# A hybrid attention decoder step on eight cores: the last key tile filled up, loads and semaphores regrouped

**Profile.** How to read it: one execution, slowest core, us unless ns; L and a number is a source line. 1 busy time by engine, 2 the same in 40 slices (tenths; PEclk the granted TensorE clock), 3 DMA queues, 4 the chain that set the end, 5 groups by cost and what they waited for, 6 DMA issues and landing times.

```text
span 431.7 us, 8945 instructions; the slowest of 8 cores (424.3 to 431.7 us)
## 1 busy us (share of the span) xinstructions
PE 416.0 (96%) x3738; PEld 386.8 (90%) x3738; DVE 184.9 (43%) x484; ACT 154.1 (36%) x354; POOL 36.9 (9%) x55
## 2 busy tenths in 40 slices
PE   6899997999999899999999999999999999999993
PEld 6899996999997676778988999999999999999993
DVE  3995686434425465549766423312111100101363
ACT  4666544454524432476556330131111110101042
POOL 1020160000003140000000000020000000000111
PEclk8999998999999999999999999999999999999998
DMA  7994065162247845995333399999999999999001
GB/s 195 303 268 136 2 159 136 35 150 52 74 103 197 286 111 162 228 194 148 99 99 102 104 287 328 320 329 322 328 330 324 336 301 342 332 335 274 7 2 50
DMA packets 27104, 85.16 MB, mean 197 GB/s; under 512 B 3944, under 2 KB 7788, under 8 KB 26616
## 3 DMA queue, kind: packets, MB, share of 16 engines
q1 hardware_dynamic: 26392, 83.14, 65.7%
q0 software_dynamic: 384, 1.18, 1.0%
q10 hardware_dynamic: 288, 0.27, 0.2%
HBM read 82.42 MB, written 5.43 MB: 203 GB/s over the span
## 4 chain that ended last, share of the span: by engine, by line
PE 86%; DMA 8%; DVE 3%; SPq 1%; issue 0%; ACT 0%; POOLq 0%; DVEq 0%
PE bank L667 25%; PE bank L972 20%; PE bank L995 13%; PE bank L949 7%; PE bank L654 4%; DMA win_v<-win_v 3%; PE bank L960 3%; PE bank L849 3%; PE bank L881 3%; DMA w<-w_first 3%; DMA w_lat<-w_lat 2%; PE bank L1002 1%; PE bank L860 1%; PE bank L715 1%; DVE w_lo L1256 1%; PE bank L818 1%
## 5 line engine op out<-in xcount | busy, mean ns | idle before, releaser
L972 PE MATMUL bank<-xg,ring 128*128 128x132 f32 x576 | 65.5, 276 | 0.0
L972 PEld LDWEIGHTS bank<-xg,ring 128*128 128x128 f32 x576 | 65.1, 190 | 0.0
L995 PE MATMUL bank<-act,ring 128*128 128x132 f32 x512 | 57.8, 276 | 0.0
L995 PEld LDWEIGHTS bank<-act,ring 128*128 128x128 f32 x512 | 57.7, 190 | 0.0
L667 PE MATMUL bank<-w_hi,x_hi 128*128 128x256 f32 (+1 forms) x224 | 41.9, 290 | 0.0
L667 PE MATMUL bank<-w_lo,x_hi 128*128 128x256 f32 (+1 forms) x224 | 40.3, 282 | 0.0
L667 PE MATMUL bank<-w_hi,x_lo 128*128 128x256 f32 (+1 forms) x224 | 40.2, 281 | 0.0
L667 PEld LDWEIGHTS bank<-w_hi,x_hi 128*128 128x128 f32 x224 | 33.4, 195 | 0.5 <-issue 0.2
L1160 ACT ACTIVATE x_sq<-x_own 128x132 f32<-128x132 f32 x16 | 5.0, 313 | 79.4 <-DVE x_own L1591 53.4
L667 PEld LDWEIGHTS bank<-w_lo,x_hi 128*128 128x128 f32 x224 | 33.0, 192 | 0.0
L667 PEld LDWEIGHTS bank<-w_hi,x_lo 128*128 128x128 f32 x224 | 32.7, 190 | 0.0
(11 more groups left out here) (324 smaller groups left out, 635.4 us busy)
## 6 DMA issues: line engine op xcount, KB each, us to landing
ring<-w_up SPq DMA_DIRECT2D x32, 512.0 KB, 19.9
ring<-w_down SPq DMA_DIRECT2D x32, 512.0 KB, 19.6
ring<-w_gate SPq DMA_DIRECT2D x16, 512.0 KB, 4.3
x<-xt SPq DMA_DIRECT2D x8, 512.0 KB, 10.8
w<-w_first SPq DMA_DIRECT2D x16, 256.0 KB, 9.9
ring<-w_merge SPq DMA_DIRECT2D x8, 512.0 KB, 11.2
ring<-w_out SPq DMA_DIRECT2D x8, 512.0 KB, 16.4
ring<-w_ple_gate SPq DMA_DIRECT2D x8, 512.0 KB, 19.1
```

The costliest lines, as they stand in the source:

```text
L972: last = pe.matmul(out[:, :TOK], w[:, k, :], x[:, k, :], start=k == 0, stop=k == KD - 1)
L995: last = pe.matmul(out[:, :TOK], w[:, k, :], m.act[:, f, :], start=f == 0, stop=f == N_UP - 1)
```

**Timings so far.**

- median of 3 executions: 436.68 us (434.01 to 438.76)
- the profiled execution: 433.72 us
- its span, slowest core (core 3): 431.7 us (all cores 424.3 to 431.7)
- PE / DVE / ACT / POOL busy: 416.0 / 184.9 / 154.1 / 36.9 us
- chain that ended last: PE 86%, DMA 8%, DVE 3%
- granted clock, by core: 0.984 to 0.992
- TensorE waits before 260 us on core 3: w_first 2.9 us, w_lat_hi 2.1 us, win_v 1.3 us
- TensorE waits for w_first / win_v on core 5: 2.1 us / 0.2 us
- TensorE waits for w_first / win_v on core 0: 1.0 us / none
- value product of 128 columns, f32, 128 or 64 rows: 273 ns
- ACT copy of 64x128 of the last key tile, 8 of them: from 257 ns

**Reference program.**

```python
qa, ka, va, qn, qpe, ckv, kpe, ga, gb = in_projection(rms_norm(xp, g_mix[i]), pos_p, w_in[i], ...)
o_a = combine_patterns([dilated_attn_prompt(qa, ka, va, w, d) for w, d in A_PATTERNS])
o_b = mla_prompt(qn, qpe, ckv, kpe, w_uk[i], w_uv[i])
xp = finish_layer(xp, o_a, o_b, ga, gb, ...)
...
k_ext = jnp.concatenate([cache_win_k[i], ka], axis=1)    # sample rows
v_ext = jnp.concatenate([cache_win_v[i], va], axis=1)
o_a = combine_patterns([dilated_attn_sample(qa, k_ext, v_ext, w, d) for w, d in A_PATTERNS])
```

**Change tried.** The warm-up is 24 fp32r products of 132 columns instead of 12 f32 products of 128. The load of the second own block is issued ahead of that of the third kv block. The cached values of the window (win_v) get their own semaphore: win_score waits for the cached keys alone and win_value for the values. The sum of squares of tile 0 is computed after two of the eight blocks of w_lat_lo, not after all. For the local heads the columns 704 to 767 of the three probability buffers are set to zero once each, and the turns, their copies and the value products then take six whole tiles.

```diff
-WARM_UP = 12
+WARM_UP = 24
@@ Memory
+        self.warm = Room(nc, expand_at, x_at)("warm", [P, TOK], F32R)
@@ load_and_store
-    for read, n in (("kv", 2), ("own", 1), ("own", 2), ("kv", 3), ("own", 3)):
+    for read, n in (("own", 1), ("kv", 2), ("own", 2), ("kv", 3), ("own", 3)):
         sp.wait_ge(g.full, filled(*last_job(read, n - (2 if read == "kv" else 1))))
         load_block(read, n)
@@
-            sp.dma_start(m.win_v[:, :, :], io["win_v"]).then_inc(g.win_in, 16)
+            sp.dma_start(m.win_v[:, :, :], io["win_v"]).then_inc(g.win_v_in, 16)
@@ multiply
     for _ in range(WARM_UP):
-        pe.matmul(products(*JOBS[SLOTS - 1])[:, :P], m.ones[:, :], m.ones[:, :], start=True, stop=True)
+        pe.matmul(products(*JOBS[SLOTS - 1])[:, :TOK], m.warm[:, :P], m.warm[:, :], start=True, stop=True)
@@ win_score
-            pe.wait_ge(g.win_in, 32)
+            pe.wait_ge(g.win_in, 16)
@@ win_value
             wait_taken("win_turn", 0)
+            pe.wait_ge(g.win_v_in, 16)
             pe.wait_ge(g.moved, 16)
@@ turn
-            keys = SEQ if n < H else KEYS
-            for at in range(0, keys, P):
-                w = min(P, keys - at)
-                last = turn(out[:w, at:at + P], m.prob[:, n % PROBS, at:at + w], whole)
+            tiles = NT if n < H else KV_TILES
+            for j in range(tiles):
+                at = slice(j * P, (j + 1) * P)
+                last = turn(out[:, at], m.prob[:, n % PROBS, at], whole)
@@ value
-                    rows = P if n < H // 2 else min(P, KEYS - j * P)
-                    v = m.vb[:rows, j, h * E:(h + 1) * E] if n < H // 2 else m.kv[:rows, 1, j, h * E:(h + 1) * E]
-                    last = pe.matmul(out[side * E:(side + 1) * E, :P], v, m.prob_t[:rows, n % 2, side, j, :], start=j == 0, stop=j == tiles - 1)
+                    v = m.vb[:, j, h * E:(h + 1) * E] if n < H // 2 else m.kv[:, 1, j, h * E:(h + 1) * E]
+                    last = pe.matmul(out[side * E:(side + 1) * E, :P], v, m.prob_t[:, n % 2, side, j, :], start=j == 0, stop=j == tiles - 1)
@@ act_program, turn
-            if n < H:
-                copy(dst, src).then_inc(done, 1)
-            else:
-                whole = KEYS // P * P
-                copy(dst[:, :whole], src[:, :whole])
-                copy(dst[:KEYS - whole, whole:whole + P], src[:KEYS - whole, whole:whole + P]).then_inc(done, 1)
+            w = SEQ if n < H else KV_TILES * P
+            copy(dst[:, :w], src[:, :w]).then_inc(done, 1)
@@ dve_program
     dve.memset(m.ones[:, :], 1.0)
+    dve.memset(m.warm[:, :].bitcast(F32), 1.0)
@@
     for k in range(KD):
+        if k == KD // QUARTERS:
+            sum_squares(0)
         dve.wait_ge(g.lat_hi, k + 1)
         dve.scalar_tensor_tensor(m.w_lat_lo[:, k, :], ...).then_inc(g.lat_lo, 1)
-    sum_squares(0)
     take_high(1)
@@ score
+            if H <= n < H + PROBS:
+                dve.memset(m.prob[:, n % PROBS, KEYS:KV_TILES * P], 0.0)
```

More of the change, by code:

```diff
@@ L419, in __init__ @@
         self.rope_spread = sem("rope_spread")
+        self.win_v_in = sem("win_v_in")
         self.normalised = sem("normalised")
```

**Forecast.** It took TensorE's queue of products as the bound (busy 416.0 of 431.7 us); 2.5 + 0.5 + 0.9 = 3.9, about 4.5 us with a better clock start, takes 436.7 to 432.2 us, range 428.0 to 436.5.

**After the run.** New time over old: 0.9923, so faster.

The changed kernel takes 430.17 us (median of 14 executions, 428.46 to 432.46), the kernel before beside it 433.68 us (14 executions, 431.84 to 438.76). The ratio is 0.9923 with a 95% interval of 0.9897 to 0.9949: 0.8% faster, 3.3 us (0.0077 x 433.7).

The account below looks back on a forecast made before the run.

Parts of the forecast that it names:

- The load order was to give 2.5 us: Sample product of the second own block: loading it first removes most of 2.9 us wait and lost clock, 2.5 us counted.
- the slowest core gains more than the chip does; I take off 1 us: Same wait: core 5 waits 2.1 us, core 0 only 1.0 us, so 3.5 us is cut by 1 us.
- The lost clock: After the wait for the second own block, granted clock 0.92 then 0.98: about 1.0 us to be regained.
- The window's semaphore was to give 0.5 us: Score of the sample's window waits 1.34 us for win_v although it reads only keys; separate semaphores save 0.5 us.
- the discount for cores that wait little: Window score: 1.2 us go, but only about 0.2 us on core 5, so 0.5 us is counted.
- The start was to give 0.9 us: Kernel start: sum of squares moves into idle DVE time; red_own's product waits 0.85 us, so about 0.9 us is saved.
- its warm-up nothing: Warm-up products at the start: counted as nothing, since the first real product waits for w_lat_hi anyway.
- a better start of the clock: Extra on the sum, for the clock at the kernel's start: the gain goes from 3.9 to about 4.5 us.
- The filled tile was to give nothing: Local heads' last key tile: removes eight ACT copies of 0.26 us from an engine that isn't limiting; no gain counted.
- The filled tile leaves products as long as before: Value products of the local heads: filling the last tile was claimed not to change their duration, so no gain there.
- The rival of the prediction: Key block's load, now later, holds ACT at its split; banks fill, PE waits some 6 us: 441 us; over 1% slower 0.06.

**Why the prediction was right, and where its steps missed.**

The forecast was 432.2 us from 436.7, 4.5 us less, with within 1% and faster by over 1% about even. Measured were 3.3 us less, 430.17 us from 433.68, which is 0.8%, with an interval of 0.5% to 1.0%. The forecast started from the median of three executions, 436.68 us, and that of 14 was 3.0 us lower, so 432.2 us lies 2.0 us above the measured time although the gain was put too high. The total came out for reasons that hold in part: one term was far too large, one was missing, and one holds a gain whose source is open.

**What made the kernel faster.** Four gaps in TensorE's queue closed or shrank, and no work was saved (PE busy 416.0 us before, 416.6 after). The largest is the wait for the late load of the second own block: with the load order alone changed, the mean span (the time from first to last instruction, averaged over the eight cores and all executions) fell by 0.93 +-0.13 us, where +- is a standard error. The window semaphore alone gave 0.41 us and the filled tile alone 0.41 us, and 0.62 us are left for the start. In the second of two sets of runs the whole change gave 2.82 +-0.26 us of mean span. No part carries the gain alone: with the load order put back in the changed kernel, 1.44 us of mean span remained.

**The load order was to give 2.5 us.** The mechanism holds. The product waited 2.9 us on the slowest core of the profile before, TensorE's granted clock was 0.60 and then 0.83 over 72 to 75 and 75 to 78 us, and after the change the wait is 1.0 us and the clock stays at 1.00. The step that failed is the size, "the slowest core gains more than the chip does; I take off 1 us": it was read from one execution, in which four of eight cores had stalled long enough to lose clock. In the profiles of three other kernels with the old order at most one core did, and with the new order alone the time fell by 0.65 us (ratio 0.9985, 0.9953 to 1.0018). The lost clock, on the other hand, was priced too low. I took 1.0 us, but the rows that I read it from, 0.92 over 15 us and 0.98 over 28 us, give 1.2 + 0.6 = 1.8 us, and so do the 0.60 and 0.83 with (0.40 + 0.17) x 3 = 1.7 us. With the old order put back in the changed kernel a core that waited only 1.4 us in all lost the same 1.7 us.

**The window's semaphore was to give 0.5 us.** With it alone the mean span fell by 0.41 +-0.16 us, and the stretch from the first product with w_uq to the first score went from 12.1 to 13.6 us by core to 12.0 to 12.1 us. That step was right, and so was the discount for cores that wait little.

**The start was to give 0.9 us and its warm-up nothing.** About 0.6 us is left for the start when the other parts are taken off; neither the moved sum nor the warm-up was run alone. The moved sum does let DVE take tile 1 at 12.97 instead of 13.94 us, and the wait for red_own is gone. The pace of the products, which I had left out, stands in its place on core 3: the products of the first latent start 0.24 us apart until 14.5 us, and red_own's product comes at 14.75 instead of 14.07 us. With the sum moved and the old warm-up kept, the first product of the sample's latents starts no earlier than before (53.2 us, mean of 16 core traces, against 53.3 of 32); with both changed it starts at 52.6 us (mean of 32). So the moved sum by itself shows no gain, and whether the warm-up was rightly counted as nothing is open: with the old one put back the mean span was 425.20 +-0.17 against 425.00 +-0.25 us, which fits both nothing and 0.6 us. The sum of the forecast also had 0.6 us for "a better start of the clock" (3.9 to 4.5 us), against its own count of nothing; no run separates that term.

**The filled tile was to give nothing.** This step failed. "The filled tile leaves products as long as before" is true of each product (273 ns) and wrong of the job: between weight loads of 128 and of 64 rows TensorE's loads stood still for 0.17 us. With whole tiles the 24 products of a value job take 1.53 instead of 1.68 us, four times, 0.6 us; with this part alone the mean span fell by 0.41 +-0.19 us, and from the first of these jobs to the end of the kernel the cores take 0.5 us less (199.7 us, mean of 24 core traces, against 199.15, mean of 56). The Trainium skill, "TensorEngine Tiling (Array Packing)", Key Properties, says that a change of the tiling mode drains TensorE. If 64 rows count as another mode, by that rule a value job with a tile of 64 rows behind tiles of 128 pays once on the way in and once on the way out, and the trace agrees with 0.17 us at the way in; on the way out the load behind it waited 0.17 us with either kernel, as the next job follows there anyway.

**The rival of the prediction did not come about.** It had the key block's load, now behind the own block's, hold up ScalarE until the four banks fill and TensorE waits some 6 us, 441 us in all. In the profile after, core 3, TensorE waits for nothing but w_first between the latents and the first product with w_uq, 1.0 us at the second own block and 0.2 us at the fourth. The 441 us come out only if the gain of the load order is lost as well (436.7 - 2.0 + 6); the text doesn't say so.

**What stays open.** What decides whether the clock falls: seven of 80 core traces show the fall, after waits of 1.4 to 3.2 us, and cores that waited up to 1.7 us kept the clock. The run that kept TensorE busy during the wait took away the fall but paid for it in products. What the start gained and by which of its two parts is read from a remainder and from starts in the traces. The ratios of the whole change beside two sets of runs, 0.9923 and 0.9889, have intervals that overlap; their difference was not looked into. The new order does not rule the stall out: in one execution of the changed kernel with the old warm-up a core waited 3.15 us for the last quarter of the same weights.

**What to carry to other kernels.**

A wait of TensorE costs its own length and sometimes the clock that falls after it, here 1.4 us and 1.7 us more on one core, and nothing more on others that waited up to 1.7 us; so look behind a stall at the granted clock and the duration of the same products before pricing it. A stall on a DMA differs from core to core and from run to run: size it from all cores and several executions, because the slowest core of one profile overstates it. Where a last tile is shorter in rows than its neighbours, filling it with zeros can be free or better on TensorE: here the change from 128 to 64 rows left a gap of 0.17 us that no product's own duration shows.

**What the runs showed of the hardware.**

Where the granted clock fell after the wait for the second own block, the loss was the same whatever the wait: over 72 to 78 us it comes to 1.7 us on each of seven cores in four kernels, which had waited 1.4 to 3.2 us. The other 73 core traces show a granted clock of 1.00 there.

The granted clock of a window and the pace of the products can disagree. After the fp32r warm-up the granted clock reads 1.00 from 7.6 to 15 us on all eight cores of the changed kernel, while products of 288 columns start 0.24 us apart, half of the pace they have later (0.13 us). With the f32 warm-up it read 0.54 to 0.77 on seven of eight cores in the profile before, where fast and slow products alternate. That the record shows only changes, and so misses a clock that has been low from the start, would fit both, but is not shown. The Trainium skill, "TensorE: Matmul & The Clock Gate", Seeing it yourself, warns that the clock's trace events have been seen to be unreliable; the trace agrees, by the 0.24 us at a granted clock of 1.00.

24 fp32r products of 132 columns took 5.4 us ahead of the first real one; 12 f32 products of 128 columns, two instructions each, took 4.3 to 5.5 us by core.
